# Gate and up weights of each expert in two 2 MB pieces instead of four of 1 MB

## The diff under test

Gate and up come as two pieces each of 2 MB; in each a partition holds four adjacent rows of the weight, one run of 16 KB. Down keeps its four pieces of 1 MB with 8 KB runs. An expert so has 8 pieces instead of 12, in the same places of `ext` and the ring. The one-hot gather takes every fourth column of the rows instead of every second, so that `xg` matches; the matmuls of the products are the same in number, size and order.

```diff
-PIECES = 3 * 4
+WIDE, NARROW = 4, 2
+LAYOUT = [("w_gate", q, WIDE) for q in range(2)] + [("w_up", q, WIDE) for q in range(2)] + [
+    ("w_down", q, NARROW) for q in range(4)]
+PIECES = len(LAYOUT)
+GATED, UPPED = 2, 4
...
         def load_piece(sp, e, p):
-            name, q = ("w_gate", "w_up", "w_down")[p // 4], p % 4
-            src = t[name][0, e, 2 * P * q:2 * P * (q + 1), :].rearrange("(p k) n -> p k n", k=2)
+            name, q, rows = LAYOUT[p]
+            src = t[name][0, e, rows * P * q:rows * P * (q + 1), :].rearrange("(p k) n -> p k n", k=rows)
             sp.dma_start(raw_piece(ring, ext, p), src).then_inc(raw_full[p], 16)
...
-                                last = nc.tensor.matmul(ps[:, c, 0:SPAN], r(adjacent(part[:, tau, :], c)),
+                                last = nc.tensor.matmul(ps[:, c, 0:SPAN], r(adjacent(part[:, tau, :], c, WIDE)),
...
-                    act.wait_ge(piece_t, PIECES * i + 4)
+                    act.wait_ge(piece_t, PIECES * i + GATED)
...
-                    act.wait_ge(piece_t, PIECES * i + 8)
+                    act.wait_ge(piece_t, PIECES * i + UPPED)
...
-                    for q in range(4):
-                        p = 4 * m + q
+                    for p, (q, rows) in pieces_of(m):
                         pe.wait_ge(raw_full[p], 16 * (i + 1))
                         if ready:
                             ready(q)
                         w = raw_piece(ring, ext, p)
-                        for k in range(2):
-                            c = 2 * q + k
+                        for k in range(rows):
+                            c = rows * q + k
                             for blk in range(blocks):
...
-def adjacent(a, c):
-
-    at = 2 * P * (c // 2)
-    return a[:, at:at + 2 * P].rearrange("p (s k) -> p k s", k=2)[:, c % 2, :]
+def adjacent(a, c, k=NARROW):
+
+    at = k * P * (c // k)
+    return a[:, at:at + k * P].rearrange("p (s k) -> p k s", k=k)[:, c % k, :]
+
+
+def pieces_of(m):
+
+    name = ("w_gate", "w_up", "w_down")[m]
+    return [(p, (q, rows)) for p, (of, q, rows) in enumerate(LAYOUT) if of == name]
+
+
+def ring_slot(p):
+
+    return (RING1 - 1, 0, 1, 1, 2, 2)[p - GATED]
...
 def raw_piece(ring, ext, p):
 
-    if p < 4:
-        return ext[:, p]
-    r, s = (RING1 - 1, p - 4) if p < 6 else ((p - 6) // 2, p % 2)
-    return ring[:, r].rearrange("p c n -> p (c n)")[:, 2 * D * s:2 * D * s + 2 * D].rearrange("p (k n) -> p k n", k=2)
+    rows = LAYOUT[p][2]
+    if p < GATED:
+        flat, at = ext[:, 2 * p:2 * p + 2].rearrange("p a k n -> p (a k n)"), 0
+    else:
+        flat, at = ring[:, ring_slot(p)].rearrange("p c n -> p (c n)"), (p % 2 if p >= UPPED else 0)
+    return flat[:, rows * D * at:rows * D * (at + 1)].rearrange("p (k n) -> p k n", k=rows)
```

More of the change, by code:

```diff
@@ L1315, in _ @@
                 sp.wait_ge(st_out, 16 * H)
-                for p in range(4):
+                for p in range(GATED):
                     load_piece(sp, 0, p)
@@ L1326, in _ @@
         sp.wait_ge(unit_t, 5 * NC)
-        for p in range(4, PIECES):
-            if p >= 6 and p % 2 == 0:
-                sp.wait_ge(unit_t, 4 * (NSLOT1 - (RING1 - 1) + p // 2 - 3 - S_H + 1))
+        for p in range(GATED, PIECES):
+            r = ring_slot(p)
+            if r < RING1 - 1 and (p == UPPED - 1 or p % 2 == 0):
+                sp.wait_ge(unit_t, 4 * (NSLOT1 - (RING1 - 1) + r - S_H + 1))
             load_piece(sp, 0, p)
@@ L1910, in strip_product @@
                         w = raw_piece(ring, ext, p)
-                        for k in range(2):
+                        for k in range(rows):
+                            c = rows * q + k
                             for a in range(2):
[L1913 to L1916, removed]
+                                at = MID * (c % 2) + STRIP * a
+                                last = nc.tensor.matmul(ps[at:at + STRIP, bank, :], lhs(c), w[:, k, HALF * a:HALF * a + HALF],
+                                                        start=c < 2 and not (ahead and c == 0), stop=c >= NC - 2 and (ahead or c == NC - 1))
+                        if c == NC - 1 and not ahead:
                             if m == 0:
@@ L1940, in product @@
                                                          stop=c == NC - 1 and ahead and blk == 0) for a in range(2)]
-                        if q == 3:
+                        if c == NC - 1:
                             if m == 0:
@@ L2105, in body @@
                         split_rows(i - 1)
-                    dve.wait_ge(piece_t, PIECES * i + 4)
+                    dve.wait_ge(piece_t, PIECES * i + GATED)
                     dve.wait_ge(fold_s, 3 * i + 1 + FOLD0)
@@ L2114, in body @@
                     nc.vector.tensor_tensor(gate[:], gate[:], sig[:], ALU.mult).then_inc(glu_s, 1)
-                    dve.wait_ge(piece_t, PIECES * i + 8)
+                    dve.wait_ge(piece_t, PIECES * i + UPPED)
                     for n, (blk, part) in enumerate(((0, slice(0, 2 * P)), (0, slice(2 * P, HALF)), (1, slice(0, HALF)))):
```

## The program it belongs to

```python
def expert_block(args):
    xb, e = args
    gate = xb @ w_gate[e] + b_gate[e]        # each of the three weights is 1024 x 1024 f32, 4 MB
    up = xb @ w_up[e] + b_up[e]
    gate = jnp.minimum(gate, SWIGLU_LIMIT)
    up = jnp.clip(up, -SWIGLU_LIMIT, SWIGLU_LIMIT)
    glu = gate * jax.nn.sigmoid(SWIGLU_ALPHA * gate)
    return ((up + 1.0) * glu) @ w_down[e] + b_down[e]
```

## Baseline

| what | value |
|---|---|
| time, median of 3 runs | 1804.9 us (1797.92 to 1805.29) |
| span of the profiled execution | 1795.0 us |
| TensorE matmul busy | 1602.2 us, 89% |
| VectorE busy | 767.2 us, 43% |
| ScalarE busy | 428.7 us, 24% |
| DMA, mean over the span | 276 GB/s, 494.60 MB |
| DMA packets | 115088, of them 65831 under 8 KB |

### Its profile

One profiled execution on the slowest core, in us unless ns is written; L12 is line 12 of the kernel. 1 busy time (PEld: TensorE's weight loads), 2 busy tenths in 40 slices (PEclk: granted clock), 3 DMA queues, 4 the chain that ended last, 5 costly groups with the idle time before them and its releaser, 6 DMA issues. The chain is left out here.

```text
span 1795.0 us, 23947 instructions
## 1 busy us (share of the span) xinstructions
PE 1602.2 (89%) x8369; PEld 843.3 (47%) x8370; DVE 767.2 (43%) x1545; ACT 428.7 (24%) x854; POOL 109.4 (6%) x200
## 2 busy tenths in 40 slices
PE   6998788899899999687999999989989999899995
PEld 3775585686556776462333333333333333333332
DVE  2355332335450001655255373463553543634626
ACT  3224112111232000223033131231331322312313
POOL 0211030211001500100000000000000000000000
PEclk9898999999899999888999999999999999999997
DMA  9462207313058224129799999999999999999991
GB/s 311 153 192 89 72 23 261 114 48 106 29 163 292 100 99 182 47 83 423 297 406 425 373 426 425 414 425 425 398 426 412 423 424 393 425 426 409 426 412 42
DMA packets 115088, 494.60 MB, mean 276 GB/s; under 512 B 9947, under 2 KB 27548, under 8 KB 65831
## 3 DMA queue, kind: packets, MB, share of 16 engines
q1 hardware_dynamic: 115034, 493.85, 69.3%
HBM read 487.39 MB, written 6.43 MB: 275 GB/s over the span
## 5 line engine op out<-in xcount | busy, mean ns | idle before, releaser
L766 PE MATMUL ps_mix<-hT,ring 128*128 128x320 f32 x896 | 258.3, 445 | 12.4 <-ACT cbuf L673 6.7
L766 PEld LDWEIGHTS ps_mix<-hT,ring 128*128 128x128 f32 x896 | 172.5, 195 | 90.3 <-issue 13.6
L1937 PE MATMUL ps_moe<-ring,hT_moe 128*64 128x512 f32 x672 | 157.3, 627 | 2.3 <-ACT hT_moe L1880 2.3
L1937 PE MATMUL ps_moe<-ext,xg 128*64 128x512 f32 x672 | 147.0, 594 | 0.5
L1937 PE MATMUL ps_moe<-ring,xg 128*64 128x512 f32 x672 | 147.1, 594 | 0.0
L2123 DVE TENSOR_SCALAR hid<-ps_moe 128x256 f32<-128x256 f32 (+1 forms) x96 | 48.8, 509 | 160.6 <-ACT hid L1872 111.5
L2109 DVE TENSOR_SCALAR gate<-ps_moe 128x1024 f32<-128x1024 f32 x32 | 39.2, 1225 | 150.0 <-ACT hid L1867 100.2
L1937 PEld LDWEIGHTS ps_moe<-ring,hT_moe 128*64 128x64 f32 x672 | 53.8, 145 | 99.0 <-issue 98.6
L2095 DVE TENSOR_TENSOR work<-work,ps_moe 128x640 f32<-128x640 f32 x128 | 99.3, 816 | 1.4 <-PE ps_moe L1953 0.3
L1937 PEld LDWEIGHTS ps_moe<-ext,xg 128*64 128x64 f32 x672 | 48.3, 137 | 94.4 <-issue 92.1
L1937 PEld LDWEIGHTS ps_moe<-ring,xg 128*64 128x64 f32 x672 | 47.1, 137 | 91.0 <-issue 91.0
(11 more groups left out here) (411 smaller groups left out, 2178.7 us busy)
## 6 DMA issues: line engine op xcount, KB each, us to landing
ext<-in_w_gate SPq DMA_DIRECT2D x128, 1024.0 KB, 14.8
ring<-in_w_up SPq DMA_DIRECT2D x128, 1024.0 KB, 15.8
ring<-in_w_down SPq DMA_DIRECT2D x128, 1024.0 KB, 11.3
ring<-in_w_in SPq DMA_DIRECT2D x18, 2048.0 KB, 8.6
ring<-in_w_ada SPq DMA_DIRECT2D x12, 2048.0 KB, 11.2
ext<-in_state_gdn_rec SPq DMA_DIRECT2D x8, 512.0 KB, 6.7
out_rec_sample<-ext SPq DMA_DIRECT2D x8, 512.0 KB, 6.1
ring<-in_w_branch_b SPq DMA_DIRECT2D x2, 2048.0 KB, 8.5
```

The costliest lines, as they stand in the source:

```text
L766: last = nc.tensor.matmul(out, ring[:, place(i), k, P * j:P * j + P], rhs[:, k, :], start=k == 0, stop=k == NC - 1)
L1937: ends = [nc.tensor.matmul(ps[MID * a:MID * a + MID, bank + blk, :], lhs(blk, c), w[:, k, HALF * a:HALF * a + HALF], start=c == 0 and not ...
```

## Expected

It took TensorE to set most of the experts' pace, with the DMA also near its limit. From 1805 us it took 5 for longer runs, added 2 for coarser pieces and 1 for the gather: about 1803 us, range 1788 to 1817.

## Measured

Slower: a run takes 1.9% more time than it did.

The changed kernel takes 1838.17 us, median of 4 runs (1833.38 to 1839.41), against 1803.35 us before (1797.92 to 1805.29): a ratio of 1.0192, with a 95% interval of 1.0165 to 1.0219. It is 34.8 us slower. The profiled execution has a span of 1831.3 us; TensorE's matmuls are busy 1628.8 us of it, 26.6 us more than before, though their number (8369) is the same.

A forecast was written before the change was run, and what follows sets the result against it.

The forecast's parts named there:

- this wider step: In the one-hot gather, reading stationary data at a wider stride was estimated to cost under 1 us.
- pieces that are used only when whole and refilled late: In the experts, a 2 MB piece is released after twice the matmuls and restarts later where the queue runs dry: 2 us.
- longer runs: Gate and up transfers: 16 KB runs give about 432 GB/s, 10 us less transfer, of which 5 us were counted as gain.
- a median of 14.8 us from issue to landing: Gate pieces in the kernel before: landing about half of an expert's time before being wanted, so TensorE sets most pace.
- The strongest way to slower: Six wide experts: with DMA at full share, 2.5 us idle at each is never made up, giving 1820 us.
- TensorE rather than the DMA sets most of the pace: Expert stage: TensorE waits only 2.8 and 2.5 us for weight pieces, and the DMA fills in behind it.

## Looking back

### Why the prediction was wrong

**The main cause: the gather's loads.** Ahead of the experts a one-hot gather (matmuls that put the tokens' rows in expert order) has to deliver the columns in the order of the wider pieces, so its stationary operand, the one that a weight load brings into TensorE, is read at a step of four columns instead of two. The prediction put this wider step at "under 1 us"; that is the step that failed. In the trace each 128x128 load went from 195 to 329 ns, and there are 240 of them on TensorE's own path. With that index changed alone the kernel took 1824.86 us against 1802.35: 22.5 of the 34.8 us that the whole change cost. The estimate was worked out from no row, though the kernel before had one to read. At the granted clock of 1.00 its matmuls and loads stood like this (timeline: start, duration, tile):

```profile
760.10 0.28 PE L1611 MATMUL ps_moe<-S,h2l 128*128 128x256 f32 x1
760.22 0.28 PE L1611 MATMUL ps_moe<-S,h2h 128*128 128x256 f32 x1
760.34 0.28 PE L1611 MATMUL ps_moe<-S,h2l 128*128 128x256 f32 x1
```

One matmul every 0.12 us, with a weight load for each and weight loads busy in every microsecond of the stretch (9.00 of 9.00 us from 759.5 to 768.5). In this stretch there was no room for a longer load. The same place after, at the same clock:

```profile
766.66 0.40 PE L1616 MATMUL ps_moe<-S,h2h 128*128 128x256 f32 x1
766.89 0.40 PE L1616 MATMUL ps_moe<-S,h2l 128*128 128x256 f32 x1
767.12 0.40 PE L1616 MATMUL ps_moe<-S,h2h 128*128 128x256 f32 x1
```

One every 0.233 us. The change was priced by the stage that it is about, the experts; its price was paid in the stage that had to be made to match.

Why a load takes longer at the wider step is not shown: the traces give durations, 195 ns at a step of 8 bytes, 329 at 16 and 338 at 32, and nothing of what happens inside a load.

Little could hide it. During the gather the first expert's weights fill every place there is, so the DMA stands still; in the changed kernel:

```profile
766.50:780.00 13.50, 13.50 (x60) 13.50 (x59) 12.53 (x48) 3.08 (x3) 0.00 (x0) 1.00 0.00 1
```

The last columns are a granted clock of 1.00, a DMA share of 0.00 and 1 GB/s.

**Coarser pieces: right mechanism, wrong size.** The prediction counted 2 us for pieces that are used only when whole and refilled late, and took off 5 us for longer runs. With the 2 MB pieces alone, the gather left as it was, the kernel took 11.8 us more, net of whatever the longer runs give back. Making TensorE wait for two 1 MB pieces at a time cost 11.2 us by itself, refilling in pairs only 4.2, and both together 10.6; so the wait for the whole piece is the larger part. Where it falls can be read from the kernel before, around one of the eight experts with two blocks of 64 tokens, each of which follows two or three narrow ones (at most 32 tokens):

```profile
1675.10 3.64 PE L1914 MATMUL ps_moe<-ext,xg 128*32 128x512 f32 x32 [0.25 <-issue]
...
1694.30 1.07 PE L1897 MATMUL ps_moe<-hid,causal 128*64 128x512 f32 x2
1695.19 2.36 PE L1937 MATMUL ps_moe<-ext,xg 128*64 128x512 f32 x10
```

and from the changed kernel at the same expert:

```profile
1727.84 1.07 PE L1902 MATMUL ps_moe<-hid,causal 128*64 128x512 f32 x2
1730.20 2.37 PE L1941 MATMUL ps_moe<-ext,xg 128*64 128x512 f32 x10 [1.29 <-DMA ext<-in_w_gate]
```

From gate to gate a narrow expert takes TensorE 20.1 us (1675.10 to 1695.19), while its weights take 29.6 us at 425 GB/s. This one uses up 9 us of what the DMA had in hand, and after two or three such experts the next gate is just arriving. With 1 MB the wide expert started at once, at 1695.19: its first gate piece had landed at 1693.7, and the other three, by their issue and landing times, came in at about 1696, 1699 and 1701 us, during its own matmuls. With 2 MB it waits until its first piece lands at 1730.2, 1.29 us here and 10.1 us at seven of the eight such places. The prediction judged by a median of 14.8 us from issue to landing and concluded that about half of an expert's time was left; these four pieces took 17.3 to 21.9 us. The reserve is used up in turns, and a median hides that.

**The strongest way to slower** that it named came near the amount of this second cost: it had the DMA idle 2.5 us more at each of six wide experts, 15 us in all, where 11.8 were measured. What was seen is mostly TensorE's wait ahead of the wide experts, and it is the smaller of the two costs of the change.

**Longer runs: the rate came, a gain in time is not shown.** The prediction expected 432 GB/s from runs of 16 KB and counted 5 us. With a third of the bytes still in runs of 8 KB, its own rates make 430 on average, and the saturated stretch moved 429, so the rate was about right. Yet 1 MB pieces with 8 KB runs, merely handled in pairs, cost 10.6 us, and the true 2 MB pieces 11.8: in the times the gain, if any, is lost in the spread, about 5 us either way. In one traced execution of each, the stretch of the experts took 987.3 us with the short runs in pairs and 982.5 with the 2 MB pieces, which would be about the 5 us that were counted; whether the longer runs pay stays open. The average over the 900 us from 850 to 1750 us was 410 GB/s before, 407 after and 405 with the short runs in pairs: whatever the rate gives, more is lost where the DMA is not kept full.

**What was right:** that TensorE rather than the DMA sets most of the pace in the experts. The matmuls' waits for weights were 5.3 us before and 15.4 after, in an expert stage of 971.7 and 981.0 us.

### What to carry to other kernels

When a layout is changed to make transfers longer, find every engine that reads the data in the matching order, and price the new step there from the trace: here one index in a preparation stage cost 22.5 us, about twice the 11.8 us of the transfers. A larger piece is also a later start for whoever waits for it (waiting for 1 MB pieces in pairs cost 11.2 us here); look at the tightest moment in the schedule, not at the median slack. Where the queue was already full of 1 MB transfers, the rate gained little from 2 MB ones: 425 to 429 GB/s here.

### What the runs showed of the hardware that was not expected

A stationary load of 128x128 float32 in the gather took 195 ns (median) at a step of 8 bytes, 329 at 16 and 338 at 32. At the step of 16 bytes TensorE's clock made no difference: the gather's matmuls start 0.233 us apart both at a granted clock of 0.50 (the first 5 us, after 5.7 us of waiting) and at 1.00, while at the step of 8 bytes they stood 0.21 us apart at 0.50 and 0.12 at 1.00. So the slower reading cost most where the clock was high.

A load's duration was also not its price here. 134 ns more on each of 240 loads would be 32 us, but loads and matmuls overlapped (with loads of 195 ns and matmuls of 283 ns, a matmul started every 0.12 us): at the high clock the matmuls moved from 0.12 to 0.233 us apart, which is 27 us over the 240. The gather grew by 20.8, because the faster one before did not run at that pace throughout: it waited 2.3 us for VectorE on the way and stood at a granted clock of 0.50 for 3.8 us at its start (755.5 to 759.3) and for 3 us more after such a wait (773 to 776). The slower one waited no more once it had begun and lost nothing to the low clock.

With runs of 16 KB instead of 8 KB for two thirds of the bytes, in transfers of twice the size, the saturated rate rose by 1%, from 425 to 429 GB/s.
